# A gated two-branch decoder layer on eight cores: the second branch in three passes from the last tile on, one gate block earlier, ScalarE's order around the step sizes

## The chip, the cores and the metric

The kernel runs on all 8 cores of one Trainium2 chip. Each core computes 128 of the 1024 rows of the output, and no core waits for another. The time is the device time of the slowest core, in microseconds (us); the median of several runs is given, and each run has its own.

## What is computed

One layer (depth 1, 1024 positions, width 1024, float32). The parts that matter here:

```
u = layer_norm(x) * (1 + scale) + shift
z, xbc, dt_raw, sc_b, sc_c, sc_x, sc_g = split(u @ w_in)
xbc = silu(causal_depthwise_conv(xbc))            # x, B, C of 8 groups, 32 heads
dt = softplus(dt_raw + dt_bias)                   # the step sizes
y = ssd_chunked_scan(x * dt, dt * -exp(a_log), B, C) + d_skip * x
y = group_rms_norm(y * silu(z)) * ssm_norm_w
y_a = y @ w_branch_a                              # first branch
v = causal_depthwise_conv(sc_c * sc_x)
y_b = (silu(sc_g) * sc_b * v) @ w_branch_b        # second branch
g_a, g_b = split(sigmoid(u @ w_gate + b_gate))    # gates, 4 blocks of 512 columns
mixed = (g_a * y_a + g_b * y_b) @ w_out
out = layer_norm(alpha * x + gate * mixed)
```

## The kernel before

The scan is causal, so each core holds the positions up to its own 128 rows and needs its B and x channels over all 1024 positions: 24 convolution tiles of 128 channels each, three for each of the 8 groups (B, x, x). Everything else is computed for the core's own 128 rows only.

**Numbers in parts.** A float32 matrix is held as a high part (rounded to the fast format, `w_hi`) and a low part (the rest, `w_lo`), and a product is made in three passes: hi times hi, hi times lo, lo times hi (`three`, L1053 to L1057). Some products use plain float32 instead, one operand pair at a time: the second branch (jobs WB) and the output projection (jobs WO), in `whole_block`, L1080. These units are called whole and need no parts.

**The ring of weights.** Weights come in units of 128x1024 (512 KB), numbered in the order of use. SyncE loads unit n into one of 3 `raw` buffers once the low part of unit n-3 is made (`load_unit`, L404); near the end four buffers more (`raw_tail`) join, whose first four loads wait until tile 23 has been multiplied. ScalarE rounds the unit into `w_hi` (`split_hi`, L491), GpSimd subtracts in four instructions into `w_lo` (`split_lo`, L645), and both rings hold 5 units. ScalarE goes through its jobs in order: before the work of a job it first makes the high parts up to four units ahead of that job's last one, so that a late load holds up whatever ScalarE has behind it.

**The order of the work** is one list, written out by hand in `schedule()` (L79 to L109), which all engines walk through, each doing its own part of a job. `P` and `Q` are the two halves of a convolution tile's product; `tap`, `conv` and `T` its convolution, SiLU and transposes; `A`, `state`, `y`, `yT`, `rms` the scan of one group (A: the decay matrix, whose exponential `e_s` ScalarE takes at L599); `C`, `SCC`, `SCX` are narrow window products, `Z`, `SG`, `SB`, `GT` blocks of 4 units for the own rows; `WA` is the first branch, one unit each; `mix`, `mT` combine the branches and transpose the result. The table `own` says which of these go with which tile; `dt`, `dtT`, `decay` near the start make the step sizes.

**Banks.** The transposes, A, state, y and yT take turns on two PSUM banks (`tb`), so that a job can start only when what lies two turns before it has been read. The transposes of tile 11 (two banks) thus wait for the reads of group 2's yT (`y_hi` L611 and `y_lo` L962) and of group 3's A (`e_s` L599).

**The bias of the gates.** SyncE requests each gate block's bias row ahead of the block's first unit, into one buffer `bg_row` (the last one into `bg_last`), and waits first until VectorE has added the former block's bias (L927):

```
                if k == len(GT_ORDER) - 1:
                    sp.wait_ge(gate_s, KT + 1)
                elif k:
                    wait_o_read(sp, ofill[("GT", GT_ORDER[k - 1])])
```

In the kernel before the gate blocks come with tiles 11 (block 2), 17 (block 3), 22 (block 1) and, between the transposes of tiles 22 and 23, block 0.

Of the kernel before, what the change touches and what calls it, by code (L numbers as in the profile page):

```python
# [80 lines left out]
def schedule():  # L81
# [16 lines left out]
    for i in range(3, 3 * GROUPS - 1):  # L98
        g, r = divmod(i, 3)
        jobs += [("P", i)] + (between.get(i, []) if r else [("A", g - 1)]) + [("Q", i), ("T", i - 1), ("tap", i)]  # L100
        jobs += own[i][0] + [("conv", i)] + own[i][1]
# [14 lines left out]
WHOLE = ("WB", "WO")  # L116
# [30 lines left out]
def build(nc, x, par_in, rows_in, w_mod, w_mod_gate, w_dt, w_units, w_windows, out):  # L147
# [44 lines left out]
    bt = place("bt", [P, CH, P])  # L192
# [11 lines left out]
    h_f = place("h_f", [P, KT, P])  # L204
    c_row = place("c_row", [1, D], at=bt_at)
# [6 lines left out]
    small_at = top[0]  # L212
    e_s = place("e_s", [P, HPG, P])
# [91 lines left out]
    tg_s = S("tg_ready")  # L305
# [76 lines left out]
    with nc.Block() as block:  # L382
# [3 lines left out]
        def _(sp):  # L386
# [68 lines left out]
            for n in range(2, n_units):  # L455
# [21 lines left out]
        def _(act):  # L477
# [50 lines left out]
            for job in jobs:  # L528
# [13 lines left out]
                elif kind == "tap":  # L542
# [12 lines left out]
                    split_hi(unit[job] - 1 + RING)  # L555
# [13 lines left out]
                elif kind == "T" and tile_kind(i)[1] == 0:  # L569
# [43 lines left out]
                elif kind == "rms":  # L613
# [3 lines left out]
                    a_.activation(yt[:], y_g[:, i % 2, :], ACT.Square, accum_out=sq[:, i:i + 1]).then_inc(sq_s, 1)  # L617
                elif kind == "mT":
# [6 lines left out]
        def _(pool):  # L625
# [99 lines left out]
        def _(dve):  # L725
# [119 lines left out]
            for job in jobs:  # L845
# [145 lines left out]
                elif kind == "WB":  # L991

                    b = i // 2
                    h = slice(HALF * b, HALF * (b + 1))
                    if i % 2 == 0:
# [5 lines left out]
                    else:  # L1001
                        wait_used(dve, job)
# [374 lines left out]
```

## Time and profile before

| | us |
|---|---|
| median of 3 runs (556.81 to 596.14) | 556.99 |
| the profiled execution, its own time | 552.09 |
| its span, slowest core (core 3) | 550.1 |
| spans of cores 0 to 7 | 549.0, 546.0, 545.5, 550.1, 549.7, 544.7, 543.0, 548.3 |
| TensorE busy, core 3 | 517.4 |
| GpSimd busy | 299.1 |
| VectorE busy | 260.3 |
| ScalarE busy | 230.7 |

All rows come from one profiled execution, with times from the span's start. PE is TensorE (PEld its weight loads), DVE VectorE, ACT ScalarE, POOL GpSimd, SPq the queue of SyncE, which issues all DMAs. L1057 is line 1057 of the kernel. "[0.91 <-POOL w_lo L645]" behind a row is the idle time before it and what ended it. PEclk is the granted TensorE clock, 1.00 being 2.4 GHz and 0.50 being 1.2 GHz.

### The profile page before, as it was taken

The page shows a single profiled execution, that of the slowest core. Times are in us where ns is not written, and L with a number is a line of the kernel's source. Part 1 is how long each engine was busy: PE and PEld are TensorE (multiplying, and loading weights), DVE is VectorE, ACT ScalarE, POOL GpSimd, SP SyncE. Part 2 cuts the span into 40 slices and gives each one's busy share as a digit, 9 for nine tenths or more (in the row PEclk, how much of TensorE's full clock was granted, in tenths as well). Part 3 has the DMA queues.
Part 4 walks back from the last instruction along what each step waited for, and adds up shares of the span by engine and source line. Part 5 has one row for each costly group of instructions (what it writes and reads, how often), then busy time and mean ns, then how long its engine had stood idle before and what let it go on. Part 6 is the DMA issues. An engine that isn't in the chain of part 4 may idle for free.

```text
span 550.1 us, 6980 instructions; the slowest of 8 cores (543.0 to 550.1 us)
## 1 busy us (share of the span) xinstructions
PE 517.4 (94%) x2576; PEld 426.1 (77%) x2576; DVE 260.3 (47%) x402; ACT 230.7 (42%) x305; POOL 299.1 (54%) x428
## 2 busy tenths in 40 slices
PE   2299989999999999999999999999999999999994
PEld 0188669888888888888888888888878888887553
DVE  4898475152435065516424642465235417326525
ACT  0677495343256325534371436143624173253200
POOL 1565624656195767684690479046902685494411
PEclk9999997999999999999999999999999999999998
DMA  8998413725157432943661266134241443239692
GB/s 254 335 336 279 139 59 112 254 63 181 38 155 228 154 116 92 282 167 105 215 197 71 64 204 200 53 114 154 76 154 39 153 149 101 97 114 275 211 311 81
DMA packets 26340, 87.78 MB, mean 160 GB/s; under 512 B 2882, under 2 KB 3138, under 8 KB 26308
## 3 DMA queue, kind: packets, MB, share of 16 engines
q1 hardware_dynamic: 26308, 87.35, 49.5%
q8 instruction: 20, 0.33, 0.2%
q14 instruction: 12, 0.10, 0.1%
HBM read 86.81 MB, written 0.52 MB: 159 GB/s over the span
## 4 chain that ended last, share of the span: by engine, by line
PE 86%; DMA 6%; DVE 3%; ACT 1%; POOL 1%; issue 1%; SPq 1%; DVEq 0%; POOLq 0%; ACTq 0%
PE pair L1055 14%; PE pair L1057 14%; PE pair L1056 14%; PE ows L1198 8%; PE ows L1055 5%; PE ows L1056 5%; PE ows L1057 5%; PE tbs L1253 4%; PE tbs L1188 3%; PE pair L1116 3%; DMA raw_tail<-w_units 3%; PE ows L1080 3%; DMA xt<-x 2%; PE pair L1123 1%; PE tbs L1106 1%; PE tbs L1261 1%
## 5 line engine op out<-in xcount | busy, mean ns | idle before, releaser
L645 POOL TENSOR_TENSOR w_lo<-raw,w_hi 128x256 fp32r<-128x256 f32 x336 | 244.7, 764 | 179.7 <-ACT w_hi L491 179.4
L1055 PE MATMUL pair<-u,w_hi 128*128 128x512 f32 x352 | 139.7, 397 | 0.0
L1057 PE MATMUL pair<-u,w_lo 128*128 128x512 f32 x352 | 137.4, 390 | 0.0
L1056 PE MATMUL pair<-u,w_hi 128*128 128x512 f32 x352 | 137.3, 390 | 0.0
L854 DVE SCALAR_TENSOR_TENSOR cv<-pair,par,cv 128x1023 f32<-128x1023 f32 (+2 forms) x72 | 92.1, 1279 | 32.5 <-ACT cv L552 30.8
L491 ACT CAST w_hi<-raw 128x1024 fp32r<-128x1024 f32 x85 | 86.2, 1044 | 48.8 <-DMA raw<-w_units 48.8
L1057 PEld LDWEIGHTS pair<-u,w_lo 128*128 128x128 f32 x352 | 66.1, 188 | 14.0
L1056 PEld LDWEIGHTS pair<-u,w_hi 128*128 128x128 f32 x352 | 66.2, 188 | 13.4 <-issue 0.2
L1055 PEld LDWEIGHTS pair<-u,w_hi 128*128 128x128 f32 x352 | 66.2, 188 | 13.4 <-issue 0.2
L881 DVE TENSOR_TENSOR xw<-tbs,wdec 128x512 f32<-128x512 f32 x32 | 20.6, 686 | 96.8 <-PE tbs L1188 96.8
L558 ACT ACTIVATE cv<-cv 128x1024 f32<-128x1024 f32 x24 | 25.5, 1061 | 79.3 <-DVE cv L854 79.3
L552 ACT ACTIVATE cv<-pair,par 128x1024 f32<-128x1024 f32 x24 | 29.1, 1212 | 61.0 <-PE pair L1057 58.6
L1198 PE MATMUL ows<-u_win,w_win 128*128 128x132 f32 x384 | 48.6, 283 | 0.0
L1198 PEld LDWEIGHTS ows<-u_win,w_win 128*128 128x128 f32 x384 | 47.0, 196 | 0.5
L1055 PE MATMUL ows<-w_hi,u 128*128 128x512 f32 x96 | 38.6, 403 | 0.0
L1056 PE MATMUL ows<-w_lo,u 128*128 128x512 f32 x96 | 37.6, 392 | 0.0
L1057 PE MATMUL ows<-w_hi,u 128*128 128x512 f32 x96 | 37.6, 391 | 0.0
L975 DVE SCALAR_TENSOR_TENSOR ya<-ows,y_rstd,ya 128x512 f32<-128x512 f32 x12 | 9.0, 746 | 50.7 <-PE ows L1057 50.7
L578 ACT COPY bt<-tbs 128x512 f32<-128x512 f32 x16 | 8.6, 588 | 45.1 <-PE tbs L1188 45.1
L1253 PE MATMUL tbs<-xw,bt 128*128 128x256 f32 x112 | 25.6, 380 | 0.0
L1188 PE MATMUL tbs<-ident,cv 128*128 128x128 f32 x192 | 24.9, 273 | 0.4 <-ACT cv L558 0.4
L1188 PEld LDWEIGHTS tbs<-ident,cv 128*128 128x128 f32 x192 | 22.3, 141 | 3.9 <-ACT cv L558 0.9
(179 smaller groups left out, 624.9 us busy)
## 6 DMA issues: line engine op xcount, KB each, us to landing
raw<-w_units SPq DMA_DIRECT2D x92, 512.0 KB, 3.9
w_win<-w_windows SPq DMA_DIRECT2D x24, 512.0 KB, 5.9
w_sc<-w_mod SPq DMA_DIRECT2D x16, 512.0 KB, 18.4
raw_tail<-w_units SPq DMA_DIRECT2D x12, 512.0 KB, 7.4
xt<-x SPq DMA_DIRECT2D x8, 512.0 KB, 9.2
wm<-w_mod_gate SPq DMA_DIRECT2D x8, 512.0 KB, 4.5
bg_row<-rows SPq DMA_DIRECT2D x3, 256.0 KB, 5.3
x_own<-x SPq DMA_DIRECT2D x1, 512.0 KB, 7.6
```

The costliest lines, as they stand in the source:

```text
L491: a_.copy(hi_unit(n), raw_unit(n)).then_inc(hi_done, 1)
L552: a_.activation(cv[:, i % CV, :], pair[i % 2][:], ACT.Identity, bias=par[:, CONV_B + ct:CONV_B + ct + 1], scale=par[:, 4 * ct + 3:4 * ct + ...
L558: a_.activation(cv[:, i % CV, :], cv[:, i % CV, :], ACT.Silu).then_inc(silu_s, 1)
L645: last = g_.tensor_tensor(lo_unit(n)[:, j, cs], raw_unit(n)[:, j, cs], hi_unit(n)[:, j, cs], ALU.subtract)
L854: v.scalar_tensor_tensor(out=tile[:, k:SEQ], in0=pair[i % 2][:, 0:SEQ - k], scalar=par[:, c4 + 3 - k:c4 + 4 - k], in1=tile[:, k:SEQ], op0= ...
L881: ins = v.tensor_tensor(xw[:, 4 * k:4 * k + 4, cols].rearrange("p c (h d) -> p c h d", h=2), bank[:].rearrange("p (c h d) -> p c h d", c=4 ...
L1055: mm(bank, s_hi, m_hi, start=start, stop=False)
L1056: mm(bank, s_hi, m_lo, start=False, stop=False)
L1057: return mm(bank, s_lo, m_hi, start=False, stop=stop)
L1188: last = tr(bank[:, P * c:P * (c + 1)], cv[:, i % CV, HALF * h + P * c:HALF * h + P * (c + 1)], ident[:])
L1198: last = mm(bank[:, 0:WIN], w_win[:, w % WIN_RING, P * k:P * (k + 1)], u_win[:, k, :], start=k == 0, stop=k == KT - 1)
L1253: mm(bank[:, 0:GW], bt[:, c, :], xw[:, c, :], start=c == 0, stop=c == CH - 2)
```

## The change

1. The second branch (WB) is made in three passes of parts. VectorE writes the product `h` over `v_sc`; a new ScalarE job `h` rounds it into `h_hi` and GpSimd subtracts into `h_lo`, once for each half. WB leaves the list of whole units, so that its 8 units get high and low parts.
2. WB 0 and WB 1 move ahead of the transposes of tile 23, to where gate block 0 was; WB 2 and WB 3 stand around the last group's `y`. The VectorE work of a finished WB half is a job of its own (`mb`).
3. Gate block 0 moves to tile 12, so that the blocks' order is 2, 0, 3, 1.
4. ScalarE takes the first tap of tile 1 ahead of the next high parts, and the window product SCC 0 stands ahead of `decay`.
5. The transposes of the last 128 positions of the eight B tiles, which nothing reads, are left out (`bt` holds 7 blocks).
6. `x_own` is requested as soon as tile 23 has been multiplied; some buffers have other places.

```
-        12: ([("C", 4)], []), 13: ...
+        12: ([("C", 4)], [("GT", 0)]), 13: ...
...
-            ("tap", 2), ("C", 0), ("decay", 0), ("SCC", 0), ("hi", ("P", 3, 0)),
+            ("tap", 2), ("C", 0), ("SCC", 0), ("decay", 0), ("hi", ("P", 3, 0)),
...
-        jobs += own[i][0] + [("conv", i)] + own[i][1]
+        jobs += own[i][0] + [("conv", i)] + [("h", k) for k in range(2) if ("qT", k) in between.get(i, [])] + own[i][1]
...
-             ("T", i - 1), ("WA", 2 * g - 2), ("GT", 0), ("T", i), ("WA", 2 * g - 1), ("A", g),
-             ("state", g), ("WB", 0), ("y", g), ("WB", 1), ("yT", g), ("rms", g), ("WB", 2), ("WA", 2 * g), ("mix", 0),
-             ("WB", 3), ("mT", 0), ("WA", 2 * g + 1), ("mix", 1), ("WO", 0), ("mT", 1), ("WO", 2), ("WO", 1), ("WO", 3)]
+             ("T", i - 1), ("WA", 2 * g - 2), ("WB", 0), ("WB", 1), ("mb", 0), ("T", i), ("WA", 2 * g - 1), ("A", g),
+             ("state", g), ("WB", 2), ("y", g), ("WB", 3), ("yT", g), ("rms", g), ("mb", 1), ("WA", 2 * g), ("mix", 0),
+              ("mT", 0), ("WA", 2 * g + 1), ("mix", 1), ("WO", 0), ("mT", 1), ("WO", 2), ("WO", 1), ("WO", 3)]
...
-WHOLE = ("WB", "WO")
+WHOLE = ("WO",)
...
-                    split_hi(unit[job] - 1 + RING)
+                    if i == 1:
+                        split_hi(unit[job] + 2)
+                    elif i:
+                        split_hi(unit[job] - 1 + RING)
...
+                elif kind == "h":
+                    wait_t_read(act, tfill[("qT", i)])
+                    a_.copy(h_hi[:, 4 * i:4 * i + 4, :], v_sc[:, 4 * i:4 * i + 4, :]).then_inc(h_hi_s, 1)
...
-            root_at[last_unit(("GT", 0))] = GROUPS - 2
-            root_at[last_unit(("WB", 3))] = GROUPS - 1
+            root_at[last_unit(("WB", 1))] = GROUPS - 2
+            root_at[unit[("WA", 2 * GROUPS - 2)]] = GROUPS - 1
+            h_at = {unit[("h", k)] + RING - 1: k for k in range(2)}
...
+                if n in h_at:
+                    ks = slice(4 * h_at[n], 4 * h_at[n] + 4)
+                    pool.wait_ge(h_hi_s, h_at[n] + 1)
+                    g_.tensor_tensor(h_lo[:, ks, :], v_sc[:, ks, :], h_hi[:, ks, :], ALU.subtract).then_inc(h_lo_s, 1)
...
-                        for c in range(4):
+                        for c in range(3 if h and tile_kind(i)[1] == 0 else 4):
...
-                elif kind in ("WB", "WO"):
+                elif kind == "WB":
 
                     bank = ow[o % 2] if i % 2 else o_bank(o)
+                    pe.wait_ge(h_lo_s, i % 2 + 1)
                     for j in range(2):
-                        if kind == "WB":
-                            wait_t_read(pe, tfill[("qT", i % 2)])
...
+                        unit_block(bank, n + j, 2 * (i % 2) + j, h_hi, h_lo)
```

ScalarE near the start, from the wait for the first tile to the first exponential of the step sizes: `cv<-pair` is a tile's first tap, `w_hi` a unit's high part, `dt_raw` the copies that the step sizes begin with, `cv<-cv` the SiLU, `dtv` the exponential. Before:

```order
L552 ACTIVATE cv<-pair,par 128x1024
L491 CAST w_hi<-raw 128x1024 x4
L552 ACTIVATE cv<-pair,par 128x1024
L537 ACTIVATE exp_a<-heads_row 128x32
L540 COPY dt_raw<-tbs 64x512 x2
L558 ACT_TABLE_LOAD
L558 ACTIVATE cv<-cv 128x1024 x2
L561 ACT_TABLE_LOAD
L561 ACTIVATE dtv_81<-dtv_80 128x256
```

And now:

```order
L553 ACTIVATE cv<-pair,par 128x1024 x2
L492 CAST w_hi<-raw 128x1024 x2
L538 ACTIVATE exp_a<-heads_row 128x32
L541 COPY dt_raw<-tbs 64x512 x2
L562 ACT_TABLE_LOAD
L562 ACTIVATE cv<-cv 128x1024 x2
L492 CAST w_hi<-raw 128x1024 x2
L565 ACT_TABLE_LOAD
L565 ACTIVATE dtv_82<-dtv_81 128x256
```

The second tap has moved ahead of the four high parts, two of which now stand behind the SiLUs.

SyncE around tiles 11 to 13: `raw` are units, `w_win` the windows, `wm` rows of the gate modulation, `bg_row` a gate block's bias. The five units behind the first `bg_row` are gate block 2 and tile 12. Before:

```order
L442 DMA bg_row<-rows 128x512
L404 DMA raw<-w_units 128x1024 [waits lo_by_pool] x5
L391 DMA wm<-w_mod_gate 128x1024 [waits gate_steps]
L431 DMA w_win<-w_windows 128x1024 [waits windows_multiplied]
L404 DMA raw<-w_units 128x1024 [waits lo_by_pool]
L431 DMA w_win<-w_windows 128x1024 [waits windows_multiplied]
```

And now:

```order
L443 DMA bg_row<-rows 128x512
L405 DMA raw<-w_units 128x1024 [waits lo_by_pool] x5
L443 DMA bg_row<-rows 128x512 [waits o_free0]
L432 DMA w_win<-w_windows 128x1024 [waits windows_multiplied]
L405 DMA raw<-w_units 128x1024 [waits lo_by_pool] x4
L392 DMA wm<-w_mod_gate 128x1024 [waits gate_steps]
```

A second bias request, with a wait for the read of gate block 2's bank, now stands ahead of the four units of gate block 0, which have the places of the units that follow tile 12 before.

GpSimd from the last tile's decay rows (`am`) on: `w_lo` four instructions for each unit, `y_rstd` the inverse root of a group. Before:

```order
L717 TENSOR_TENSOR am_lo<-tri,a_lo 128x512
L645 TENSOR_TENSOR w_lo<-raw,w_hi 128x256 x20
L654 TENSOR_SCALAR ms<-sq 128x1
L656 TENSOR_TENSOR y_rstd<-ms,mhalf 128x1
L645 TENSOR_TENSOR w_lo<-raw_tail,w_hi 128x256 x8
L654 TENSOR_SCALAR ms<-sq 128x1
L656 TENSOR_TENSOR y_rstd<-ms,mhalf 128x1
L645 TENSOR_TENSOR w_lo<-raw_tail,w_hi 128x256 x4
```

And now:

```order
L720 TENSOR_TENSOR h_lo<-v_sc,h_hi 128x512
L731 TENSOR_TENSOR am_hi<-tri,a_hi 128x512
L731 TENSOR_TENSOR am_lo<-tri,a_lo 128x512
L654 TENSOR_TENSOR w_lo<-raw,w_hi 128x256 x20
L663 TENSOR_SCALAR ms<-sq 128x1
L665 TENSOR_TENSOR y_rstd<-ms,mhalf 128x1
L654 TENSOR_TENSOR w_lo<-raw_tail,w_hi 128x256 x16
L654 TENSOR_TENSOR w_lo<-raw,w_hi 128x256 x8
L663 TENSOR_SCALAR ms<-sq 128x1
L665 TENSOR_TENSOR y_rstd<-ms,mhalf 128x1
L654 TENSOR_TENSOR w_lo<-raw,w_hi 128x256 x4
```

Behind the first root there were 12 subtractions (3 units) and now there are 28 (7 units), with the last inverse root ahead of the last unit.

## Rows read from the trace of the kernel before

**Rows 1.** The page, part 1: busy time, share of span, instructions.

```profile
PE 517.4 (94%) x2576; PEld 426.1 (77%) x2576; DVE 260.3 (47%) x402; ACT 230.7 (42%) x305; POOL 299.1 (54%) x428
```

**Rows 2.** Cores: span and mean granted TensorE clock.

```profile
core 3: 550.1 us, clock 0.991
```

**Rows 3.** Waits of TensorE, core 3: total us, times, longest.

```profile
PE tbs L1179 <- DVE a_t L837: 2.0, 1, 2.0
```

**Rows 4.** Waits of TensorE, core 4.

```profile
PE tbs L1172 <- ACT dt_raw L540: 1.8, 1, 1.8
```

**Rows 5.** Waits of TensorE, core 6.

```profile
PE tbs L1179 <- DVE a_t L837: 1.3, 1, 1.3
```

**Rows 6.** Windows, core 3: busy us by engine, PEclk, DMA share, GB/s.

```profile
81.70:84.80 3.10, 3.10 (x17) 3.10 (x17) 2.51 (x6) 1.20 (x3) 2.48 (x4) 0.66 1.02 395
84.80:88.30 3.50, 3.50 (x18) 3.50 (x18) 1.81 (x3) 1.65 (x3) 2.04 (x2) 0.50 0.67 167
88.30:89.70 1.40, 1.40 (x6) 1.17 (x6) 1.36 (x2) 1.00 (x2) 0.00 (x0) 0.56 0.03 12
493.00:510.00 17.00, 15.64 (x75) 12.42 (x74) 10.05 (x15) 6.66 (x7) 7.80 (x13) 1.00 0.83 244
```

**Rows 7.** Window of core 4, same columns.

```profile
75.00:80.00 5.00, 5.00 (x17) 3.92 (x17) 3.22 (x8) 4.40 (x5) 0.00 (x0) 0.71 0.00 0
```

**Rows 8.** Timeline of TensorE: core 3, then core 4, then core 6.

```profile
94.42 1.04 PE L1188 MATMUL tbs<-ident,cv 128*128 128x128 f32 x8
...
81.49 1.03 PE L1188 MATMUL tbs<-ident,cv 128*128 128x128 f32 x8
...
75.67 1.04 PE L1188 MATMUL tbs<-ident,cv 128*128 128x128 f32 x8
...
89.27 1.04 PE L1188 MATMUL tbs<-ident,cv 128*128 128x128 f32 x8
```

**Rows 9.** Timeline of ScalarE, core 3 (start us, us, what), step sizes.

```profile
67.34 1.05 ACT L491 CAST w_hi<-raw 128x1024 fp32r<-128x1024 f32 x1 [5.74 <-DMA raw<-w_units]
```

**Rows 10.** Timeline of VectorE, core 3: bias added to gate block 2.

```profile
273.48 0.69 DVE L927 TENSOR_TENSOR tz<-ows,bg_row 128x512 f32<-128x512 f32 x1 [0.49 <-PE ows L1057]
```

**Rows 11.** Timeline of the DMA queue (SyncE), core 3.

```profile
262.68 0.33 SPq L404 DMA_DIRECT2D raw<-w_units  x1
```

**Rows 12.** Tile bg_row: its requests, ns min/median/max.

```profile
L442 SPq DMA_DIRECT2D bg_row<-rows x3: 430/619/1486, 230.8 to 439.8; - x3
```

**Rows 13.** The page, part 6: KB each, median us from issue to landing.

```profile
raw<-w_units SPq DMA_DIRECT2D x92, 512.0 KB, 3.9
```

**Rows 14.** Timeline of ScalarE, core 3, tiles 11 and 12.

```profile
274.00 2.93 ACT L491 CAST w_hi<-raw 128x1024 fp32r<-128x1024 f32 x3
...
282.19 1.05 ACT L491 CAST w_hi<-raw 128x1024 fp32r<-128x1024 f32 x1 [3.83 <-DMA raw<-w_units]
...
284.56 0.60 ACT L599 ACTIVATE e_s<-tbs 128x512 f32<-128x512 f32 x1
```

**Rows 15.** Chain that ended last, core 3 (start us, us, what).

```profile
285.08 0.87 PE tbs L1188 x8
...
508.70 3.44 PE ows L1080 x8
```

**Rows 16.** Timeline of TensorE, core 3, tail.

```profile
495.30 0.39 PE L1055 MATMUL ows<-w_hi,u 128*128 128x512 f32 x1
...
500.51 0.39 PE L1057 MATMUL ows<-w_hi,u 128*128 128x512 f32 x1
...
503.35 0.47 PE L1055 MATMUL ows<-w_hi,y_hi 128*128 128x512 f32 x1 [0.91 <-POOL w_lo L645]
```

**Rows 17.** Timeline of GpSimd, core 3, tail.

```profile
483.09 11.36 POOL L645 TENSOR_TENSOR w_lo<-raw,w_hi 128x256 fp32r<-128x256 f32 x16 [0.23 <-ACT w_hi L491]
...
520.81 3.24 POOL L645 TENSOR_TENSOR w_lo<-raw_tail,w_hi 128x256 fp32r<-128x256 f32 x4 [1.52 <-ACT w_hi L491]
```

**Rows 18.** Timeline of VectorE, core 3, tail.

```profile
521.98 0.75 DVE L986 SCALAR_TENSOR_TENSOR mx<-ows,y_rstd,tg 128x512 f32<-128x512 f32 x1 [1.93 <-PE ows L1057]
```

More of the change, by code:

```diff
@@ L191, in build @@
     bt_at = top[0]
-    bt = place("bt", [P, CH, P])
+    bt = place("bt", [P, CH - 1, P])
     xw_at = top[0]
@@ L203, in build @@
     v_sc = place("v_sc", [P, KT, P], at=xt_at + 28672)
-    h_f = place("h_f", [P, KT, P])
-    c_row = place("c_row", [1, D], at=bt_at)
+    h_hi = place("h_hi", [P, KT, P], F32R)
+    h_lo = place("h_lo", [P, KT, P], F32R, at=xt_at + 28672)
     b_scale1 = place("b_scale1", [P, KT], at=xw_at + 7488)
@@ L212, in build @@
     small_at = top[0]
+    c_row = place("c_row", [1, D], at=small_at)
     e_s = place("e_s", [P, HPG, P])
@@ L304, in build @@
     yhi_s = S("y_hi_written")
-    tg_s = S("tg_ready")
+    tg_s, h_hi_s, h_lo_s = S("tg_ready"), S("h_hi_written"), S("h_lo_written")
     bg_in, x_own_in, late_in, last_s = S("gate_block_bias_in"), S("x_own_in"), S("late_in"), S("last_columns")
@@ L460, in _ @@
                 if n == unit[("WO", 1)]:
-                    wait_o_read(sp, ofill[("GT", 0)])
+                    wait_used(sp, ("P", 3 * GROUPS - 1))
                     sp.dma_start(x_own[:], x[OWN:SEQ, :]).then_inc(x_own_in, 16)
@@ L576, in _ @@
                     for k in range(2):
+                        n_c = (4, 3)[k]
                         wait_t(act, t + k)
-                        a_.copy(bt[:, 4 * k:4 * k + 4, :], tb[(t + k) % 2][:].rearrange("p (c n) -> p c n", c=4)
+                        a_.copy(bt[:, 4 * k:4 * k + n_c, :],
+                                tb[(t + k) % 2][:, 0:P * n_c].rearrange("p (c n) -> p c n", c=n_c)
                                 ).then_inc(t_free[(t + k) % 2], 1)
@@ L990, in _ @@
                     v.tensor_tensor(mx[:, h], mx[:, h], mb[:, h], ALU.add).then_inc(mx_s, 1)
-                elif kind == "WB":
-                    b = i // 2
+                elif kind == "WB" and i % 2 == 0 or kind == "mb":
+                    b = i if kind == "mb" else i // 2
                     h = slice(HALF * b, HALF * (b + 1))
-                    if i % 2 == 0:
+                    if kind == "WB":
                         dve.wait_ge(tg_s, 4)
@@ L1001, in _ @@
                     else:
+                        job = ("WB", 2 * b + 1)
+                        o = ofill[job]
                         wait_used(dve, job)
@@ L1011, in _ @@
                     wait_o_read(dve, ofill[("SCX", 4 * i + 3)])
-                    v.tensor_tensor(h_f[:, 4 * i:4 * i + 4, :].rearrange("p c n -> p (c n)"), tb[t % 2][:],
+                    v.tensor_tensor(v_sc[:, 4 * i:4 * i + 4, :].rearrange("p c n -> p (c n)"), tb[t % 2][:],
                                     v_sc[:, 4 * i:4 * i + 4, :].rearrange("p c n -> p (c n)"), ALU.mult
@@ L1227, in _ @@
                         columns(high, n, range(half, KT), last_columns).then_inc(last_s, 1)
-                elif kind in ("WB", "WO"):
+                elif kind == "WB":
                     bank = ow[o % 2] if i % 2 else o_bank(o)
+                    pe.wait_ge(h_lo_s, i % 2 + 1)
                     for j in range(2):
-                        if kind == "WB":
-                            wait_t_read(pe, tfill[("qT", i % 2)])
-                        else:
-                            wait_t_read(pe, tfill[("mT", i % 2)])
-                        whole_block(bank, n + j, 2 * (i % 2) + j, h_f if kind == "WB" else m_f)
+                        unit_block(bank, n + j, 2 * (i % 2) + j, h_hi, h_lo)
+                elif kind == "WO":
+                    bank = o_bank(o)
+                    wait_t_read(pe, tfill[("mT", 0)])
+                    for j in range(2):
+                        whole_block(bank, n + j, j, m_f)
                 elif kind == "A":
```

2 rows, old and new, of the table own are left out of this document.

## The prediction

> **What bounds the kernel now.** I read the page's busy times first: TensorE is busy for 517.4 us, 94% of the slowest core's span [rows 1]. Nothing else comes near (GpSimd has 54%), so work taken off TensorE counts in full, work put on it too, and another engine matters only where it makes TensorE wait. Then the cores: the metric is the slowest one, core 3 with 550.1 us [rows 2], while core 6 needs 543.0. Then the waits of TensorE: on core 3 the largest one after the start is 2.0 us for the step sizes (`a_t`) [rows 3]; core 4 waits 1.8 us for `dt_raw` instead [rows 4], core 6 only 1.3 us [rows 5]. Then the windows around that wait, for the granted clock: behind its wait core 3 runs 3.1 us at 0.66, 3.5 us at 0.50 and 1.4 us at 0.56 of the full clock [rows 6], so it lost 1.05 + 1.75 + 0.62 = 3.4 us more than the wait. Core 4 shows 0.71 over 5 us behind its own wait [rows 7], 1.45 us lost. So a wait of some 2 us can cost twice. Last I followed each moved job back to its loads: one wait of SyncE decides the middle of the kernel.
>
> **The start: ScalarE's order.** In the kernel before ScalarE stands 5.74 us on a load before it makes a high part, and only then takes the second tap [rows 9]. The tap, the VectorE steps and the SiLU behind it lead to the step sizes. Now the tap comes first, and SCC 0 (a window product of some 1.8 us) stands ahead of `decay`, so the wait for `a_t` should go, on each core, and that for `dt_raw` too. What is late next is SCC 0's own bank, free by then. I compare the cores by the start of tile 1's transposes, the first job behind this part. Core 6 needs 89.27 - 75.67 = 13.6 us from tile 0's transposes to there [rows 8], of which 1.3 are the wait [rows 5]: 12.3 without. Core 4 begins at 81.49 [rows 8]; without its 1.75 us wait [rows 4] and the 1.45 us of slow clock it begins at 78.3 and reaches tile 1 at 90.6. The latest core today is core 3 at 94.42 [rows 8]. So the slowest core gains **3.8 us**; between 2.0 (only the wait goes) and 5.8 (all that core 3 loses there).
>
> **The transposes left out.** Eight transposes of 128 columns; eight take 0.87 us [rows 15]: **-0.9 us**.
>
> **Gate block 0, moved to tile 12.** The work is the same, 24 matmuls, first start 495.30, last start 500.51 [rows 16]: 23 steps of 0.2265 us, so 5.4 us for 24. I count it as +5.4 here and let WB 0 and 1, which have as many matmuls, take its old place in the tail.
>
> **What the move does to the loads.** Block 0's units are requested behind its bias row, and that request waits until VectorE has read gate block 2's bank. This is at 273.48 + 0.69 = 274.2 [rows 10]. In the kernel before, the first unit behind tile 12 was requested at 262.68 [rows 11], 11.5 us earlier. Queued behind that wait on SyncE are the window of C 4 and all four units of the block. ScalarE, in its order, makes three high parts of these units ahead of gate block 2's tanh and of `y_hi`, and the fourth ahead of `e_s`, and TensorE's transposes of tile 11 need both `y_lo` and `e_s` read. Now the times. The bias request takes 0.62 us [rows 12] and the window's about as long as a unit's 0.33 [rows 11], so the first unit is requested at 275.2; alone it would land after 3.9 us [rows 13], at 279.1. Ahead of it are 0.79 MB of bias and window; at the 395 GB/s that the core has moved at best in these rows [rows 6] they take 2.0 us, 1.0 of it beyond the lead that they have. So it lands at 280.1. From the high part of the same place in the ring (274.00) to the end of `e_s` (284.56 + 0.60 = 285.2) the kernel before needs 11.2 us [rows 14], a chain without slack: high part, low part, request of the unit three further on, ScalarE idle until it lands (3.83 us), high part, table load, exponential. The same chain now ends at 280.1 + 11.2 = 291.3. The second half of tile 11's transposes starts at 285.08 + 0.43 = 285.5 today [rows 15]. TensorE waits **5.8 us**. The bounds: 4.8 if the unit lands as if alone, 8.3 if the burst lands as late as loads in the tail do (2.5 us later). The block itself then waits for nothing: its parts are made while TensorE stands.
>
> **The clock behind it.** Waits of 1.8 and 2.0 us cost 1.45 and 3.4 us of clock [rows 6, 7]; this one is near three times as long and on every core, so I take the middle, **+2.5 us**, between 0 and 3.4. The Trainium skill (TensorE: Matmul & The Clock Gate, Part 1: The HAM clock gate) says that the array falls to 1.2 GHz when it idles and returns to 2.4 GHz under sustained work; by that rule the fall here is certain. The trace agrees that it can happen, on 2 of the cores shown.
>
> **The tail.** *Work.* WB has 16 block steps in float32; four of them (two records each) take 3.44 us [rows 15], all 13.8 us. WB 2 and 3 in three passes are 24 matmuls, 5.4 us. WB 0 and 1 have the place of gate block 0. So -8.3 us.
> *Waits.* WB's units now need GpSimd, 4 instructions each: 16 took 11.36 us [rows 17], 2.84 for a unit. Today the chain starts at 483.09. Now it starts some 3.1 us later: h_hi (a cast of half a unit, 0.6) comes first on ScalarE, GpSimd waits for it and makes h_lo (1.4, as two of its instructions). Four units and the fifth end at 500.4, the root (0.9) at 501.3, WA 13 at 504.2 (today 503.3, with a TensorE wait of 0.91 [rows 16]), the four units of WB 2 and 3 at 515.5, WA 14 at 518.4, root, WA 15 at 522.2. Against TensorE's own progress that leaves waits of 1.1 (WB 1), 1.5 (WA 13), 0.4 (VectorE, with four more steps ahead of tile 23's), 0.6 (WB 3), 1.3 (`y_lo` and WA 14), 1.7 (mT 0) and 0.2 (WA 15). That before mT 0 has lost its cover: VectorE needs 0.75 us and a second step like it [rows 18] between WA 14 and mT 0, and WB 3 ran there. Sum 6.8 us, where today it is 2.0. So the tail gives -8.3 + 4.8 = **-3.5 us**. Bounds: if GpSimd is never late only 3.0 of the waits are left, -7.3. If each of nine units takes the 3.24 us of the last one today [rows 17], +0.1.
> The Trainium skill (SBUF, Who interferes with whom) says that a VectorE instruction with two SBUF inputs locks GpSimd out while it reads, and the tail is full of such (`ya`, `mb`, `mx`). That speaks against this change, and the 3.24 us agrees. By it the tail would be worth about nothing.
>
> **The sum**, against the profiled execution's own time, 552.1 us (span 550.1 and 2.0 around it): -3.8 - 0.9 + 5.4 + 5.8 + 2.5 - 3.5 = +5.5, so 557.6. The median of the runs lies 4.9 above the profiled one (557.0), and I carry that: **562.5 us**. A measurement tells about 2% from no change, 11 us here: this is within it, on the slow side.
>
> **Rivals.**
> *The middle wait is hidden.* If ScalarE's chain had slack that these rows don't show, 5.8 and 2.5 go: 554.2 us. For it: only one profiled execution shows the chain. Against it: `e_s` ends 0.3 us ahead of its transposes [rows 14, 15], and the units are requested 12 us later. Chance 0.12.
> *GpSimd keeps up in the tail.* Then 3.8 us more are won there: 558.7 us. For it: GpSimd has 46% of its time free. Against it: that time lies elsewhere, 7 units in a row have to go through at 2.84 us each where TensorE uses one in 1.4. Chance 0.10.
> *The clock falls in the tail, on the slow side.* Between 503 and 523 TensorE would wait six or seven times, up to 1.7 us. If the granted clock falls behind two of these on the slowest core, each costs what it did on core 3, 3.4 us: 562.5 + 6.8 = 569.3 us, slower by over 2%. It decides from one fall on more than I count (566), two for the bound. For it: 2.0 us sufficed at the step sizes. Against it: today's waits of 0.45 and 0.91 at 501 to 504 left the clock at 1.00 over the whole window [rows 6]. The Trainium skill (the same page, A second HAM failure mode) says that frequent short gaps between groups of matmuls can make the clock swing; by that rule this rival holds. Chance 0.13.
> My forecast has 0.65; its own range is 556 to 569.
>
> **The numbers.** The lower ends of the terms together (5.8 won at the start, 4.8 of wait, no clock, 7.3 won in the tail) give 553.2; the upper ends 571. The range 553 to 569 leaves out little but the full upper ends and the worse part of the third rival. Slower by over 2% (above 568.1): 0.13, from the third rival and the forecast's upper end. Faster by over 2% (below 545.9): 0.02, since it would take every lower end and no gate block. Within 2%: 0.85.
>
> **What would show it.** Right: no wait for `a_t` or `dt_raw` on any core, clock 1.00 from 80 to 90 us, tile 1's transposes 12.3 us behind tile 0's; a TensorE wait of 5 to 7 us inside the transposes of tile 11, ended by `e_s`, on every core, with lower clock behind it; SyncE's second bias request right behind VectorE's 273.5; in the tail waits for `w_lo`, and about 1.7 us before mT 0. Wrong: no wait at tile 11; loads of gate block 0 requested before gate block 2's bias is added; clock below 1 after 500 us; TensorE's waits in the tail below 3 us.

## The result and the profile after

The changed kernel takes 564.74 us in the median of 6 runs (563.96 to 565.56), the kernel before 556.9 beside it: a ratio of 1.0174 with a 95% interval of 1.015 to 1.0199. It is slower by 1.7%, within the 2% named ahead. The prediction said 562.5 (553 to 569).

The profiled execution took 565.48 us by its own time, 13.4 more than that of before (552.09). Its slowest core is core 6 with a span of 563.8 us. The page's part 1 (busy time, share of the span, instructions) says that TensorE worked no longer than before [rows 1], so the time is waiting and slow clock:

```profile
PE 516.7 (92%) x2584; PEld 428.7 (76%) x2584; DVE 266.9 (47%) x402; ACT 238.6 (42%) x315; POOL 326.6 (58%) x462
```

The timeline of TensorE on core 6 (start us, us, what, idle time before it), with the first transposes of tiles 0, 1, 10, 11 and 12, the last matmul of tile 23's product, five of the six waits of the tail and the last matmul:

```profile
77.72 0.93 PE L1204 MATMUL tbs<-ident,cv 128*128 128x128 f32 x7
...
82.09 0.54 PE L1195 MATMUL tbs<-a_t,strict 128*128 128x224 f32 x2
...
89.67 1.03 PE L1204 MATMUL tbs<-ident,cv 128*128 128x128 f32 x8
...
262.81 1.03 PE L1204 MATMUL tbs<-ident,cv 128*128 128x128 f32 x8
...
284.74 0.63 PE L1204 MATMUL tbs<-ident,cv 128*128 128x128 f32 x4 [3.84 <-DVE y_lo L976]
290.70 1.11 PE L1204 MATMUL tbs<-ident,cv 128*128 128x128 f32 x4 [5.33 <-ACT e_s L605]
...
315.28 0.93 PE L1204 MATMUL tbs<-ident,cv 128*128 128x128 f32 x7
...
505.80 0.40 PE L1073 MATMUL pair<-u,w_lo 128*128 128x512 f32 x1
...
508.21 0.66 PE L1204 MATMUL tbs<-ident,cv 128*128 128x128 f32 x4 [1.58 <-DVE y_lo L976]
...
518.63 0.48 PE L1071 MATMUL ows<-w_hi,y_hi 128*128 128x512 f32 x1 [1.87 <-POOL w_lo L654]
...
531.30 0.50 PE L1071 MATMUL ows<-w_hi,h_hi 128*128 128x512 f32 x1 [0.70 <-POOL w_lo L654]
...
534.67 0.47 PE L1071 MATMUL ows<-w_hi,y_hi 128*128 128x512 f32 x1 [1.48 <-DVE y_lo L976]
...
538.37 0.91 PE L1315 MATMUL tbs<-ident,mx 128*128 128x128 f32 x4 [2.07 <-DVE mx L1004]
...
555.16 1.03 PE L1231 MATMUL tbs<-raw_tail,m_f 128*128 128x256 f32 x4
```

The same marks on core 3 of the kernel before (tiles 10 and 12, tile 23's last matmul, the last one):

```profile
266.95 1.04 PE L1188 MATMUL tbs<-ident,cv 128*128 128x128 f32 x8
...
301.88 1.03 PE L1188 MATMUL tbs<-ident,cv 128*128 128x128 f32 x8
...
492.80 0.40 PE L1057 MATMUL pair<-u,w_lo 128*128 128x512 f32 x1
...
541.50 1.03 PE L1215 MATMUL tbs<-raw,m_f 128*128 128x256 f32 x4
```

From these rows the 13.7 us between the two slowest spans can be laid out by stretches:

| stretch, slowest core before and after | before | after | change | predicted |
|---|---|---|---|---|
| up to tile 1's transposes [rows 8] | 94.42 | 89.67 | -4.75 | -3.8 |
| tile 1 to tile 10 | 172.5 | 173.1 | +0.6 | (part of the -0.9) |
| tile 10 to tile 12 | 34.9 | 52.5 | +17.5 | +5.4 + 5.8 + 2.5 = +13.7 |
| tile 12 to the end of tile 23's product | 191.2 | 190.8 | -0.4 | (part of the -0.9) |
| from there to the last matmul | 49.5 | 50.2 | +0.7 | -3.5 |

At the start `decay` (82.09) has no wait any more and tile 1 follows tile 0 by 12.0 us; no core waits for `a_t` or `dt_raw` as in [rows 3 to 5]. In the middle there are two waits where one was predicted, 3.84 us for `y_lo` ahead of the first half of tile 11's transposes and 5.33 for `e_s` ahead of the second, on every core (6.0 to 9.2 us together). The timelines of SyncE's queue, ScalarE and VectorE on core 6 show where they come from:

```profile
269.34 0.69 DVE L941 TENSOR_TENSOR tz<-ows,bg_row 128x512 f32<-128x512 f32 x1 [0.48 <-PE ows L1073]
...
270.06 0.33 SPq L443 DMA_DIRECT2D bg_row<-rows  x1
...
270.91 12.63 SPq L405 DMA_DIRECT2D raw<-w_units  x4
...
279.28 1.05 ACT L492 CAST w_hi<-raw 128x1024 fp32r<-128x1024 f32 x1 [9.32 <-DMA raw<-w_units]
...
290.05 0.60 ACT L605 ACTIVATE e_s<-tbs 128x512 f32<-128x512 f32 x1
```

SyncE's request of the second bias row stands right behind VectorE's read (269.34), as predicted; the first unit is requested at 270.91. Its high part starts at 279.28, 8.4 us later. What lies between shows in the windows of core 6 (busy us of TensorE, its weight loads, VectorE, ScalarE, GpSimd; granted clock, DMA share, GB/s):

```profile
80.00:90.00 10.00, 10.00 (x65) 8.97 (x64) 7.43 (x13) 6.13 (x9) 4.96 (x6) 1.00 0.76 209
272.00:276.00 4.00, 4.00 (x20) 3.27 (x19) 0.00 (x0) 0.00 (x0) 0.00 (x0) 1.00 0.90 101
276.00:278.00 2.00, 2.00 (x10) 1.66 (x9) 0.00 (x0) 0.00 (x0) 0.00 (x0) 1.00 0.99 383
286.00:288.00 2.00, 0.00 (x0) 0.00 (x0) 0.17 (x1) 0.31 (x1) 2.00 (x4) 0.50 1.05 338
291.00:296.00 5.00, 5.00 (x23) 4.81 (x22) 1.41 (x4) 2.96 (x3) 3.36 (x5) 0.50 0.92 258
...
538.00:542.00 4.00, 3.63 (x11) 3.05 (x12) 0.33 (x2) 0.59 (x1) 0.80 (x1) 0.57 0.43 126
542.00:546.00 4.00, 4.00 (x14) 2.01 (x13) 1.33 (x2) 0.12 (x1) 0.00 (x0) 1.00 0.24 53
```

From 272 to 276 us the DMA engines are busy 90% of the time and move only 101 GB/s. What stands first on the queue then is the bias row, one row of 2 KB that goes to 128 partitions. Behind it they move 383. Cores 1, 3, 5 and 6 ask for it within 0.43 us (270.06 to 270.49). The clock stands at 0.50 (1.2 GHz) from 286 on, after TensorE has idled, and still from 291 to 296, while TensorE works without a gap; in the tail it is at 0.57 from 538 to 542, after the wait ahead of mT 0, and back at 1.00 (2.4 GHz) from 542 on. The tail of before had 1.00 behind its waits of 0.45 and 0.91 us [rows 6].

Slowed executions are left out of the comparisons: two of the kernel before (596.14 and 628.47 us, which are in its median of 556.9 and not in the ratio of 1.0174), and in eight of the experiments cores 4 to 7, which ran at a lower mean clock (0.83 to 0.98) in every execution, those of the kernel before too, so that there only cores 0 to 3 count.

### The profile page after: what moved, and what is told of

Read it like the earlier page. It is cut to its first block and busy times, and to the rows that moved or that the text cites. A ratio compares the mean times of both kernels' runs of the same rounds, so it can differ in the third digit from the quotient of the medians.

```text
span 563.8 us, 7043 instructions; the slowest of 8 cores (557.4 to 563.8 us)
## 1 busy us (share of the span) xinstructions
PE 516.7 (92%) x2584; PEld 428.7 (76%) x2584; DVE 266.9 (47%) x402; ACT 238.6 (42%) x315; POOL 326.6 (58%) x462
## 5 line engine op out<-in xcount | busy, mean ns | idle before, releaser
L654 POOL TENSOR_TENSOR w_lo<-raw,w_hi 128x256 fp32r<-128x256 f32 x364 | 265.6, 766 | 179.3 <-ACT w_hi L492 179.3
L492 ACT CAST w_hi<-raw 128x1024 fp32r<-128x1024 f32 x92 | 93.5, 1044 | 68.8 <-DMA raw<-w_units 66.2
L1204 PE MATMUL tbs<-ident,cv 128*128 128x128 f32 x184 | 25.3, 277 | 11.2 <-ACT e_s L605 5.8
L583 ACT COPY bt<-tbs 128x512 f32<-128x512 f32 (+1 forms) x16 | 7.7, 535 | 43.1 <-PE tbs L1204 43.1
```

The lines of the kernel that those rows point to most:

```text
L492: a_.copy(hi_unit(n), raw_unit(n)).then_inc(hi_done, 1)
L654: last = g_.tensor_tensor(lo_unit(n)[:, j, cs], raw_unit(n)[:, j, cs], hi_unit(n)[:, j, cs], ALU.subtract)
L1204: last = tr(bank[:, P * c:P * (c + 1)], cv[:, i % CV, HALF * h + P * c:HALF * h + P * (c + 1)], ident[:])
```

## The experiments

Twelve runs. The runs with the bias behind the units, with its own buffer, with the start alone and with the whole second branch are given by their median and ratio to the kernel before, with the 95% interval. For the other eight, all on one other chip, the number is the latest span of cores 0 to 3 (mean clock 0.98 to 1.00), the median over 7 to 11 executions. The kernel before has 551.2 us by it beside the first four of them and 551.1 beside the other four. The intervals of these ratios are from resampling the executions.

### SyncE's wait: the bias row behind the units

```
-            gt_at = {unit[("GT", b)]: b for b in GT_ORDER}
+            gt_at = {unit[("GT", b)] + 3: b for b in GT_ORDER}
```

> The changed kernel, each gate block's bias row requested ahead of the block's last unit instead of its first. Theory (SyncE's request of block 0's bias stands on VectorE's read of block 2 and holds back four units): both waits inside tile 11's transposes go, the clock stays at 1.00 there, and from the start of tile 10's transposes to that of tile 12's it takes 35.0 (as before) + 5.4 (the gate block) = 40.4 us on every core, where the changed kernel needs 49.6 to 52.4; the time falls by 9 to 12 us, to some 554 us. Rival (eight units in a row are too many for the ring of three buffers and GpSimd, whoever requests them): a wait of at least 4 us stays, and the time falls by less than 5.

564.08 us, ratio 1.0015 (0.9987 to 1.0043): 1.6% or 9 us below the changed kernel's ratio. The 554 us that were expected can't be compared, since the kernel before needed 563.96 on this chip. The waits at tile 11 are gone on seven cores, one has 0.6 us; on core 6, TensorE and SyncE's queue:

```profile
264.90 1.03 PE L1204 MATMUL tbs<-ident,cv 128*128 128x128 f32 x8
...
306.98 1.05 PE L1204 MATMUL tbs<-ident,cv 128*128 128x128 f32 x7
...
260.63 9.87 SPq L405 DMA_DIRECT2D raw<-w_units  x3
272.15 0.33 SPq L443 DMA_DIRECT2D bg_row<-rows  x1
```

The first units are now requested at 260.63, and the bias row waits for VectorE alone at 272.15, with three units ahead of it. From tile 10 to tile 12 it takes 42.1 us (41.1 to 42.5 by core), not the 40.4 expected; on core 6 the granted clock was below 1.00 from 280 to 300 us (last section), and on the other chip the same stretch took 40.2 us on two cores. The theory holds, the rival (the burst of eight units) falls.

### A buffer of its own for the row

```
+    bg_own = place("bg_own", [P, HALF], at=xt_at + 8192 + 2048)
...
-                elif k:
+                elif k == 2:
                     wait_o_read(sp, ofill[("GT", GT_ORDER[k - 1])])
```

> The changed kernel with the bias row still ahead of block 0's first unit, but in a buffer of its own, so that SyncE does not wait for VectorE. If the wait of SyncE is the whole cause: as in the run with the bias behind the units, 40.4 us from tile 10 to tile 12, 9 to 12 us faster than the changed kernel. If the transfer of the bias row itself (85 to 118 GB/s at a full DMA share behind its request, on the four late cores at once) carries part of it: the first high part comes more than 5 us behind its unit's request again, and 1 to 4 us of wait stay inside tile 11's transposes.

564.29 us, 1.0011 (0.9985 to 1.0036), and only core 6 waits at tile 11, 0.7 us. Without SyncE's wait there is no wait of TensorE to speak of. The run does not price the row's own transfer: without the wait SyncE asks for it at 255.48 (core 3), 8 us ahead of the first unit, when the queue is empty.

### The wait without the row

SyncE waits at the old place, and the row goes ahead of the block's last unit:

```
+                if n == unit[("GT", 0)]:
+                    wait_gate_bias(1)
```

> The changed kernel; SyncE waits for VectorE's read of gate block 2's bank where it did, ahead of block 0's first unit, but the bias row itself is requested only ahead of the block's last unit. Theory (the wait makes 6 us of the 9.2 us, and the row's transfer, which four cores ask for at once, the rest): the first high part comes 5 to 6 us behind its unit's request instead of 7 to 8.4, the two waits sum to 4 to 7 us instead of 6.0 to 9.2, the time falls by 2 to 4 us. Rival (the row's transfer costs nothing, as in the run where it had its own buffer): waits and time as in the changed kernel, within 1 us.

> The changed kernel as it is, beside the other three. With the bias request behind the units the ratio to the kernel before was 1.0015, the changed kernel's own 1.0174: if these hold side by side, it is 1.2 to 2.0% over the kernel before here, and its two waits inside tile 11's transposes are there on every core (49 us or more from tile 10's to tile 12's transposes). If the 9 us of difference were one of chips, the ratio is below 1.006.

The changed kernel again: 563.4 us against 551.2, ratio 1.022 (1.020 to 1.025), so the difference is no matter of chips. Without the row ahead of the units: 561.6, 1.9 us less (0.1 to 4.1 by resampling), just under the 2 to 4 expected. ScalarE's first high part behind SyncE's wait, and TensorE at the second half of tile 11's transposes, core 1; first without the row, then the changed kernel:

```profile
273.09 1.05 ACT L497 CAST w_hi<-raw 128x1024 fp32r<-128x1024 f32 x1 [4.61 <-DMA raw<-w_units]
...
284.07 1.12 PE L1209 MATMUL tbs<-ident,cv 128*128 128x128 f32 x4 [3.35 <-ACT e_s L610]
```

```profile
280.44 1.06 ACT L492 CAST w_hi<-raw 128x1024 fp32r<-128x1024 f32 x1 [9.44 <-DMA raw<-w_units]
...
290.74 1.11 PE L1204 MATMUL tbs<-ident,cv 128*128 128x128 f32 x4 [4.20 <-ACT e_s L605]
```

On cores 1 and 3 the high part comes 4.1 and 4.2 us behind its unit's request instead of 8.5 and 7.1, and TensorE waits 4.0 and 4.1 us instead of 8.2 and 6.7. The prediction's sum gives this too: its 5.8 us less 0.6 for the row's request, which no longer stands ahead, less 0.8 for the landing (4.1 where it had 4.9) and less 0.3 for the chain behind it (10.9 where it had 11.2) are 4.1. On cores 0 and 2 the high part comes after 6.8 and 6.1 us, and there the waits are 7.6 and 6.2 (changed: 7.2 and 8.0), outside the expected 4 to 7 on core 0. The row now stands ahead of the fourth unit, and `e_s` is late by it; why the first unit lands late there too is open. So where the row stands ahead of the burst it costs 0.6 to 4.3 us of landing, by core, and the wait alone is the larger part: 8.2 of the 10.1 us that the next run wins back.

### The block three tiles later

```
-        12: ([("C", 4)], [("GT", 0)]),
...
-        15: ([("C", 5)], []),
+        12: ([("C", 4)], []),
...
+        15: ([("C", 5)], [("GT", 0)]),
```

> The changed kernel with gate block 0 at tile 15 instead of tile 12, its bias row ahead of its first unit as in the changed kernel. Theory (it is the nearness of block 2, one tile earlier, that makes SyncE wait, since one buffer holds both rows): by tile 15 block 2's bank is long read, no wait inside any tile's transposes, the time as with the bias behind the units, 9 us less than the changed kernel, ratio 1.000 to 1.005. Rival (a gate block between tiles of scan work always costs a wait, since its four units come in a burst): a wait of 3 us or more at tile 14's or 15's transposes.

553.3 us, ratio 1.004 (1.002 to 1.005), 10.1 us less than the changed kernel's 563.4, with nothing else altered. No wait at tile 14 or 15; at tile 11 at most 0.3 us on cores 0 to 3, where core 0 of the kernel before had 0.8. It is the nearness of block 2 that costs.

### The start, and the transposes

```
-            ("tap", 2), ("C", 0), ("decay", 0), ("SCC", 0), ("hi", ("P", 3, 0)),
+            ("tap", 2), ("C", 0), ("SCC", 0), ("decay", 0), ("hi", ("P", 3, 0)),
...
+                    if i == 1:
+                        split_hi(unit[job] + 2)
```

> The kernel before with ScalarE's order at tile 1's first tap and SCC 0 ahead of decay, and nothing else of the change. Theory: tile 0's to tile 1's transposes 12.0 us on every core with no wait for a_t or dt_raw, 1.5 to 5.5 us less than before; the time falls by 2 to 5 us, to some 553 us. Rival (what is gained at the start is lost again at a later wait, since the loads and GpSimd set the pace up to tile 10): from tile 1 to tile 10 it takes 1.5 us or more over the 172.5 us of before, and the time falls by less than 1.5.

560.51 us, ratio 0.9955 (0.9928 to 0.9982): 2.5 us faster, between 1.0 and 4.1 by the interval. Whether some of the gain is lost up to tile 10, as the rival has it, can't be read here: the stretch takes 176 to 180 us, and no trace of the kernel before was taken on this chip. Tile 0 to tile 1 takes 12.0 or 12.1 us on every core; core 3 as example:

```profile
76.96 1.04 PE L1191 MATMUL tbs<-ident,cv 128*128 128x128 f32 x8
...
89.00 1.04 PE L1191 MATMUL tbs<-ident,cv 128*128 128x128 f32 x8
```

```
-                        for c in range(4):
+                        for c in range(3 if h and tile_kind(i)[1] == 0 else 4):
```

> The kernel before with ScalarE's order at the start and the transposes that nothing reads left out; the second branch, the gate blocks and the tail as before. Theory: the 2.5 us (0.9955) of the start alone and 0.9 more, a ratio of 0.993 to 0.995, and faster than every kernel with the gate block moved. Rival (the transposes lie beside other waits): no more than the start alone, 0.9955 or above.

With the transposes left out too 547.3 us against 551.1, ratio 0.993 (0.991 to 0.995): the lowest time of all kernels on this chip, 1.3 us under the next one (0.7 to 2.4 by resampling). That the transposes alone give the 0.9 us isn't shown, since the two ratios come from two chips and their intervals overlap.

### The second branch whole again

```
-WHOLE = ("WO",)
+WHOLE = ("WB", "WO")
...
-                        unit_block(bank, n + j, 2 * (i % 2) + j, h_hi, h_lo)
+                        whole_block(bank, n + j, 2 * (i % 2) + j, v_sc)
```

> As the run with the bias behind the units, but the second branch in plain float32 (whole units, no parts, no h_hi or h_lo) at the changed kernel's places. TensorE has 16 x 0.86 - 48 x 0.2265 = 2.9 us more work. Theory (parts in the tail cost more waits than they save, since GpSimd makes 28 more instructions for them): the waits for w_lo, for y_lo inside tile 22's transposes and the fall of the clock go, and the kernel is 2 to 5 us faster than the run with the bias behind the units. Rival (the waits are those of VectorE and ScalarE between y, yT and mix): they stay, and it is 1 to 3 us slower.

569.88 us, 1.0118 (1.0079 to 1.0158): 5.8 us over the run with the bias behind the units. The theory (2 to 5 us faster) falls, and the rival (1 to 3 us slower) gave too little. TensorE's waits on core 3 (total us, times, longest):

```profile
PE tbs L1204 <- ACT cv L562: 2.8, 1, 2.8
...
PE ows L1096 <- DMA raw<-w_units: 1.5, 1, 1.5
```

The wait for `y_lo` inside tile 22's transposes goes and others come: whole units hold their `raw` buffers until TensorE has used them, so the next ones land late (1.5 us), and the SiLU of tile 23 stands on ScalarE behind the high part of such a late unit (2.8). So at the changed kernel's places three passes are better than whole units. At the places of before TensorE waited for no whole unit of the second branch.

### GpSimd's load in the tail

The bias row stands behind the units here, and VectorE makes `h_lo`, in a job of its own; GpSimd's two instructions for it go (the code is shortened):

```
+                elif kind == "hl":
+                    ks = slice(4 * i, 4 * i + 4)
+                    dve.wait_ge(h_hi_s, i + 1)
+                    v.tensor_tensor(h_lo[:, ks, :], v_sc[:, ks, :], h_hi[:, ks, :], ALU.subtract).then_inc(h_lo_s, 1)
```

> As the run with the bias behind the units, and h_lo made by VectorE (idle for some 10 us there) behind its y_g instead of by GpSimd ahead of am_hi. Theory (GpSimd's late start sets the tail's first waits): the waits for y_lo inside tile 22's transposes (0.9 to 1.1), for w_lo at WA 13 (1.2 to 1.5) and at WB 3 go, those for y_lo at WA 14 (1.5) and before mT 0 (2.1) stay; 2 to 4 us less than the run with the bias behind the units, about 0.5% below the kernel before. Rival (the loads set the pace, since the raw buffers come free late, or VectorE's port slows GpSimd as much): less than 1 us gained.

> The run with the bias behind the units and h_lo by VectorE once more, beside the other three. From the cores of the first die, where it stood level with the kernel before (549.5 against 551.2 us for the latest core's span, within 2): a ratio of 0.997 to 1.000, 0.3 to 0.5% below the kernel with the bias behind the units alone (1.0015).

551.5 us the first time, ratio 1.0005 (0.998 to 1.002), and 552.5 the second, 1.0025 (0.999 to 1.006). Both were expected below the kernel before (by 0.5%, then 0.997 to 1.000), and neither is. The wait inside tile 22's transposes is gone and the two for `w_lo` come to 2.0 us on core 0 instead of 2.8; from tile 23's product to mT 0 it takes 29.7 to 30.6 us instead of 31.4 to 31.6 in the changed kernel. The waits ahead of WA 14 and mT 0 stay, as expected. Against the 553.3 of the block at tile 15, which has no wait in the middle either and its h_lo on GpSimd, it is 1 to 2 us, less than the 2 to 4 expected.

On top of that, WA 15 ahead of mT 0:

```
-              ("mT", 0), ("WA", 2 * g + 1), ("mix", 1),
+             ("WA", 2 * g + 1), ("mT", 0), ("mix", 1),
```

> As the run with h_lo by VectorE, and WA 15 multiplied ahead of mT 0, where TensorE waits 2.1 us for mx. Theory (its low parts are ready by then, GpSimd being earlier): the wait for mx shrinks from 2.1 to about 0.7, another 1 to 1.5 us less. Rival: GpSimd has WA 15's parts later than 536 us, the wait becomes one for w_lo and nothing is gained.

554.0 us, ratio 1.005 (1.003 to 1.009): 1.5 to 2.5 us slower than with `h_lo` on VectorE alone. The rival holds, the wait is now one of 2.6 us for WA 15's low parts, TensorE's waits on core 0:

```profile
PE ows L1076 <- POOL w_lo L655: 4.6, 3, 2.6
```

On top of both, VectorE makes the low parts of three units of the tail (the list is shortened):

```
+        jobs += [("lo", ("WB", 0, 1))] if i == 22 else []
...
+             ("lo", ("WB", 3, 1)), ("state", g), ("WB", 2), ("y", g), ("lo", ("WA", 2 * g + 1, 0)), ("WB", 3),
```

> As the run with WA 15 ahead of mT 0 (bias behind the units, h_lo by VectorE), and VectorE makes the low parts of three units of the tail in its idle stretches: the second of WB 0 behind h_lo, the second of WB 3 ahead of state, WA 15's behind y. Theory (GpSimd, busy without a gap from before WA 12 to WA 15, is what the tail waits for): the waits for w_lo at WA 13 (0.8), WB 3 (1.1) and WA 15 (2.6) go, the wait for mx shrinks from 2.1 to 0.6, that for y_lo at WA 14 (1.5) stays; 28 us or less from tile 23's product to mT 0 without WA 15 (29.7 with h_lo by VectorE alone), and 2.5 to 4 us less than that run. Rival (VectorE's steps on state, y and mix come later by as much, or its reads slow GpSimd): within 1 us of that run.

548.6 us, ratio 0.9955 (0.994 to 0.998), 2.9 to 3.9 us less than with h_lo alone on VectorE and 5.4 less than the run before. It is the best of the kernels with the second branch in parts, and still 1.3 us above the 547.3 of the kernel that left the second branch as it was. TensorE's waits on core 1, then a row of VectorE on core 0 and one of GpSimd on core 1:

```profile
PE ows L1077 <- DVE y_lo L978: 1.5, 1, 1.5
PE ows L1077 <- POOL w_lo L656: 1.1, 2, 0.7
...
PE tbs L1321 <- DVE mx L1006: 0.3, 1, 0.3
```

```profile
509.00 1.58 DVE L787 TENSOR_TENSOR w_lo<-raw,w_hi 128x1024 fp32r<-128x1024 f32 x1 [1.49 <-ACT w_hi L494]
...
499.12 14.25 POOL L656 TENSOR_TENSOR w_lo<-raw_tail,w_hi 128x256 fp32r<-128x256 f32 x16
```

The wait for `mx` is 0.3, that for `w_lo` 1.1 here and 2.5 on core 0, so it did not go entirely; from tile 23's product to mT 0 it takes 27.1 to 28.4 us without WA 15. VectorE needs 1.3 to 1.8 us for a unit, GpSimd 2.8; but GpSimd's 16 instructions take 14.25 us in this stretch, where VectorE works beside it, and 11.14 in the changed kernel at 499.17 (row further down), where VectorE idles for all but the last 2.8 us. The Trainium skill (SBUF — State Buffer, Who interferes with whom) says that the two share a pair of ports under an exclusive lock; the rows agree.

The clock behind the wait ahead of mT 0, windows of core 0, first with h_lo on VectorE (wait 2.0 us; 0.57 of full clock), then with the low parts on VectorE too (0.3; full clock, 2.4 GHz):

```profile
523.00:527.00 4.00, 4.00 (x9) 2.27 (x8) 1.44 (x2) 0.00 (x0) 0.00 (x0) 0.57 0.41 131
```

```profile
523.00:527.00 4.00, 3.02 (x11) 1.46 (x10) 2.06 (x4) 0.59 (x1) 0.00 (x0) 1.00 0.68 273
```

## Why the prediction came out as it did

By its steps the prediction was 7.9 us too low: it said 557.6 for the profiled execution, which took 565.48, so +5.5 was forecast and +13.4 came. The median hides this. I had carried the 4.9 us by which the profiled execution of before lay under its median, and the changed kernel's lies 0.7 over its own. That 562.5 stands 2.2 us beside 564.74 is luck.

*The start* held: the stretch is 12.0 us (12.3 said), no wait is left, the slowest core gained 4.7 (3.8 said, bounds 2.0 and 5.8; the upper one should have been 5.4, the 2.0 of wait and the 3.4 of clock). By itself it was worth 2.5 us of the median.

*The block's own work*, +5.4, held: with h_lo on VectorE tile 10 to tile 12 takes 40.2 us on two cores at full clock, 5.4 more than the 34.8 of the undisturbed cores before.

*The wait in the middle* had the right cause and chain, and one term of it was mis-sized. From the first high part to the end of `e_s` it said 11.2 us; it was 279.28 to 290.65, 11.4, on core 6 and on two more, and 10.2 to 10.5 on the other five. For the landing of the first unit it said 4.9 us behind the request (3.9 and 1.0 for what is ahead, at 395 GB/s); it was 8.4 on core 6, 6.6 to 8.2 on the others. From 272 to 276 us core 6 moved 0.40 MB at 101 GB/s, which at 395 would have taken 1.0 us: that is 3.0 of the 3.5 us. They make 5.8 into 9.3, and 3.84 + 5.33 = 9.2 were measured. My upper bound of 8.3 was too low for cores 1, 5 and 6. That the wait is split over `y_lo` and `e_s` I had not seen; it changes nothing in the sum.

*The clock behind it*, +2.5, held: of the 17.5 us more between tiles 10 and 12, 5.4 are work and 9.2 wait, which leaves 2.9. TensorE worked at 0.50 of the clock from 290.7 to some 296.2 us, half of which is lost, 2.7 us. The Trainium skill (TensorE: Matmul & The Clock Gate, Part 1: The HAM clock gate) has the array at 1.2 GHz when it idles; here it did so on all eight cores.

*The tail*, -3.5, is the step that failed: it was +0.7, beyond its upper bound of +0.1. The work fell by the 8.3 us. Of the waits those at WB 1 (1.1) and WA 15 (0.2) did not come, and five were right to within 0.4 us (WA 13 1.87, `dx` 0.5, WB 3 0.70, WA 14 1.48, mT 0 2.07). The one that I left out is the 1.58 us inside tile 22's transposes. I had GpSimd start some 3.1 us later, which it did (1.79 us idle and 1.45 for h_lo), and followed that only to the low parts. But ScalarE makes a high part ahead of `y_hi`, of a unit that is requested when GpSimd has freed a buffer, and so `y_lo` was late too (with `h_lo` on VectorE this wait went). ScalarE's and GpSimd's rows, and VectorE's last step ahead of mT 0:

```profile
505.87 1.05 ACT L492 CAST w_hi<-raw 128x1024 fp32r<-128x1024 f32 x1 [6.59 <-DMA raw<-w_units]
...
495.58 1.45 POOL L720 TENSOR_TENSOR h_lo<-v_sc,h_hi 128x512 fp32r<-128x512 f32 x1 [1.79 <-ACT h_hi L626]
...
499.17 11.14 POOL L654 TENSOR_TENSOR w_lo<-raw,w_hi 128x256 fp32r<-128x256 f32 x16
...
515.05 12.62 POOL L654 TENSOR_TENSOR w_lo<-raw_tail,w_hi 128x256 fp32r<-128x256 f32 x16
...
537.13 1.09 DVE L1004 TENSOR_TENSOR mx<-mx,mb 128x512 f32<-128x512 f32 x1
```

The price of a unit was mis-sized as well. I took 2.84 us for each and kept 3.24 for the bound. Where VectorE works beside GpSimd the four units from 515.05 on took 12.62 us (3.2 each), the next two 3.3 each and WA 15's 3.7: 3.0 us more for seven units. VectorE's last step ahead of mT 0 took 1.09 us on core 6 (1.1 on every core, 0.7 to 1.1 in the kernel before) where I had 0.75, and that is most of what this wait has over its 1.7. How much of the other waits is due to the two engines side by side no run separates. The prediction had named the lock between the two engines beside its sum and left it out of it; the tail worth about nothing that it gave by that lock is near the +0.7.

Recorded waits came to 8.2 us where I had 6.8. Then 1.4 us are the clock (from mT 0 to the last matmul 17.8 us on core 6, 16.4 on cores 1, 2 and 5, where it did not fall). A recorded wait also understates what it costs by some 0.2 us: the next matmul starts 0.31 us later instead of 0.23, and the idle time of a row begins at the end of a 0.39 us matmul whose successor would have started after 0.23. The tail has six such waits now and had four before, which gives some 0.4. About 1 us of the 4.2 stays open.

*The rivals.* The middle wait was not hidden. GpSimd did not keep up. The clock fell in the tail, on five of eight cores, once and for 1.4 us, not twice for 3.4.

The runs on cores 0 to 3 of one chip split the 12.2 us into steps from kernel to kernel: start and transposes -3.8 (547.3 - 551.1), the second branch in parts with the block at tile 15 +6.0 (553.3 - 547.3), the block beside block 2 +10.1 (563.4 - 553.3). That they add up is arithmetic and checks nothing; the single steps can be held against mine, which were -4.7, 5.4 - 3.5 = +1.9 and +8.3. The second one is furthest off.

## What to carry to other kernels

Before a block of work is moved, follow each request that it brings to its queue: one request that waits for a buffer holds up everything behind it on that queue, and the cure was to ask for the row where its data is needed, not where the block begins. Work saved on the busiest engine by loading a second one pays only if that second engine has slack in that very stretch: 8.3 us less of TensorE's work gave +0.7. A third engine that stood idle (VectorE) won some of it back (548.6 us), but the kernel that left the second branch alone (547.3) was not reached. In a chain of waits follow a delay through every engine that it passes, not only the one that it starts on.

## What was not expected of the hardware

With a row of 2 KB sent to 128 partitions the four cores that asked for it within 0.43 us moved 66 to 141 GB/s from 272 to 276 us, at a DMA share of 0.77 to 1.05. Cores 0, 2, 4 and 7 had asked 1.1 to 2.4 us earlier and moved 104 to 174 GB/s from 270 to 272 and 365 to 394 in the next 2 us. Without the row ahead of the burst cores 0 to 3 of the other chip moved 279 to 367 GB/s in the first 4 us of theirs. Whether it is the one row, or the cores together, that slows it was not tried.

On the chip of the first four runs the granted clock was below 1.00 in long stretches without any wait, in every kernel. Windows of core 0 with the bias behind the units:

```profile
100.00:120.00 20.00, 20.00 (x97) 17.09 (x96) 8.05 (x13) 9.46 (x12) 12.45 (x18) 0.91 0.59 180
112.00:120.00 8.00, 8.00 (x33) 6.76 (x32) 1.35 (x3) 4.38 (x6) 7.18 (x10) 0.81 0.20 72
```

TensorE is busy all the time in both. The 0.91 is a mean of two levels: the clock is 1.00 up to 110 us and 0.81 from 112 to 120, and 0.81 is also what core 6 has from 285 to 295. So beside 1.00 and the 0.50 behind a wait these rows show a third level, without any idle time of TensorE ahead of it. Tile 1 to tile 10 took 176 to 181 us there and 172.5 in the trace of before. Why is open.
